# First norm's shift and scale applied per feature, and a new order of the first loads

## The diff under test

The plan has one bank for `ad0` instead of four, and `hT` first. x, the norm's row and the identity are loaded ahead of the adaLN weights, and the other constants between the first and the second piece of the projections' weights. Each adaLN load takes 256 rows of all 2048 columns of a group instead of all rows of 512 columns, two neighbouring rows to a partition; the vector c is laid out to match, and the product accumulates load by load. In the first group the norm without modulation is written to `h` and transposed ahead of the adaLN product, whose start value is now the bias row. The adaLN rows are transposed by four instructions into one bank, from which VectorE takes shift and 1 + scale as columns by feature. The copies of `hT` out of PSUM, half on VectorE and half on ScalarE, apply them. The small products `convT` and `rel` stand behind the first two pieces (`qk`), and `ada_t` of the other two groups begins with the new function `ada_rows_t`.

```diff
-    for name, n in (("ag0", 1), ("ad0", 4), ("hT", 4), ("convT", 1), ("rel", 1), ("qk", 4), ("dq", 6), ("v", 2), ("z", 2), ("ab", 1),
+    for name, n in (("hT", 4), ("ag0", 1), ("ad0", 1), ("qk", 4), ("convT", 1), ("rel", 1), ("dq", 6), ("v", 2), ("z", 2), ("ab", 1),
...
         def ada_loads(g):
-            for j in range(4 * g, 4 * g + 4):
-                load1(CH, A["w_ada"][0, :, j * CH:(j + 1) * CH], (f"ag{g}", 0))
+
+            for a in range(4):
+                loads1.append((split(slot(len(loads1) % RING), 2),
+                               A["w_ada"][0, 2 * P * a:2 * P * (a + 1), 4 * CH * g:4 * CH * (g + 1)]
+                               .rearrange("(p k) n -> p k n", k=2), (f"ag{g}", 0)))
...
-        def ada_t(pe, g):
+        def ada_rows_t(pe, g):
 
             pe.wait_ge(*B.room(f"ag{g}"))
-            rows, ws = B.bank(f"ag{g}"), []
-            for i in range(4):
-                w, landed = w1_slot(ada_at[g] + i)
-                pe.wait_ge(*landed)
-                ws.append(split(w, KT))
-            for k in range(KT):
-                for i in range(4):
-                    pe.matmul(rows[32 * i:32 * i + 32, :], silu_c[:, k, :], ws[i][:, k, :], start=(k == 0), stop=False)
-            if g == 0:
-                pe.wait_ge(S["x_in"], 3 * 16)
+            rows = B.bank(f"ag{g}")
             for i in range(4):
                 j = 4 * g + i
-                ins = pe.matmul(rows[32 * i:32 * i + 32, :], ident[0:12, j:j + 1].to_broadcast([12, 32]), badr[0:12, :],
-                                start=False, stop=True)
+                pe.matmul(rows[32 * i:32 * i + 32, :], ident[0:12, j:j + 1].to_broadcast([12, 32]), badr[0:12, :],
+                          start=True, stop=False)
+            for a in range(4):
+                w, landed = w1_slot(ada_at[g] + a)
+                pe.wait_ge(*landed)
+                for k in range(2):
+                    for i in range(4):
+                        ins = pe.matmul(rows[32 * i:32 * i + 32, :], silu_c[:, 2 * a + k, :],
+                                        split(w, 2)[:, k, i * CH:(i + 1) * CH], start=False, stop=(a == 3 and k == 1))
             ins.then_inc(B.full(f"ag{g}"), 1)
+
+        def ada_t(pe, g):
+            ada_rows_t(pe, g)
...
+            for dst2, src2 in ((x[:, :, :], A["x"][0].rearrange("(t p) n -> p t n", p=P)),
+                               (normw[0][:], A["norm1_w"][0].partition_broadcast(P)), (ident, consts[:, 0:P])):
+                sp.dma_start(dst2, src2).then_inc(S["x_in"], 16)
             for n, (dst, src, _) in enumerate(loads1):
-                if n == 4:
-
-                    for dst2, src2 in ((con[:], consts), (x[:, :, :], A["x"][0].rearrange("(t p) n -> p t n", p=P)),
-                                       (normw[0][:], A["norm1_w"][0].partition_broadcast(P))):
-                        sp.dma_start(dst2, src2).then_inc(S["x_in"], 16)
+                if n == 5:
+                    sp.dma_start(con[:, P:], consts[:, P:]).then_inc(S["con_in"], 16)
...
-            modulate(v, then, 0, 0, ("ad0", 3), 1)
+            v.wait_ge(S["rs"], 1)
+            for tt in range(TT):
+                v.scalar_tensor_tensor(out=h[:, tt, :], in0=x[:, tt, :], scalar=rs[:, tt:tt + 1], in1=normw[0][:],
+                                       op0=ALU.mult, op1=ALU.mult).then_inc(S["h_new"], 1)
+            v.wait_ge(*B.ready("ad0"))
+            turned = B.bank("ad0")[:].rearrange("p (b i r) -> p i b r", b=4, i=4)[:, :, :, 0]
+            v.tensor_copy(shift_c, turned[:, 0:2, :])
+            v.tensor_scalar(scale_c, turned[:, 2:4, :], 1.0, None, ALU.add).then_inc(B.free("ad0"), 1)
+            v.wait_ge(*B.taken("ad0"))
+            for j in (1, 3):
+                v.wait_ge(*B.ready("hT", j))
+                for i in range(2):
+                    k = 2 * j + i
+                    ins = v.tensor_scalar(hT[:, k, :], bview(B.bank("hT", j), 2)[:, i, :], scale_c[:, k // 4, k % 4:k % 4 + 1],
+                                          shift_c[:, k // 4, k % 4:k % 4 + 1], ALU.mult, ALU.add)
+                ins.then_inc(B.free("hT", j), 1)
...
-            ada_s(act, 0)
-            out_of_psum(act, "hT", 4, lambda j: hT[:, 2 * j:2 * j + 2, :].rearrange("p a b -> p (a b)"))
+            ada_rows_s(act, 0)
+            act.wait_ge(*B.taken("ad0"))
+            for j in (0, 2):
+                act.wait_ge(*B.ready("hT", j))
+                for i in range(2):
+                    k = 2 * j + i
+                    ins = act.activation(hT[:, k, :], bview(B.bank("hT", j), 2)[:, i, :], ACT.Identity,
+                                         scale=scale_c[:, k // 4, k % 4:k % 4 + 1], bias=shift_c[:, k // 4, k % 4:k % 4 + 1])
+                ins.then_inc(B.free("hT", j), 1)
+            out_of_psum(act, "qk", 4, lambda j: qkT[:, 2 * j:2 * j + 2, :].rearrange("p a b -> p (a b)"))
...
         def _(pe):
+            pe.wait_ge(S["x_in"], 3 * 16)
+            pe.wait_ge(S["h_new"], 2)
+            to_features(pe, B, "hT", lambda k, tt: h[:, tt, k * P:(k + 1) * P])
             pe.wait_ge(S["first_in"], 2 * 16)
             pe.wait_ge(S["cs"], 1)
-            ada_t(pe, 0)
-            pe.wait_ge(S["h_new"], 2)
-            to_features(pe, B, "hT", lambda k, tt: h[:, tt, k * P:(k + 1) * P])
-            pe.wait_ge(S["small_in"], 8 * 16)
-            pe.wait_ge(*B.room("convT"))
-            pe.transpose(B.bank("convT")[:, 0:48], convrow[0:48, :], ident[0:48, 0:48]).then_inc(B.full("convT"), 1)
-            pe.wait_ge(*B.room("rel"))
-            pe.matmul(B.bank("rel")[0:8, :], thin[0:32, 0:8], c("bucket", 32), start=True, stop=True)\
-              .then_inc(B.full("rel"), 1)
+            ada_rows_t(pe, 0)
+            pe.wait_ge(*B.taken("ag0"))
+            pe.wait_ge(*B.room("ad0"))
+            for b in range(4):
+                ins = pe.transpose(B.bank("ad0")[:, b * P:(b + 1) * P], ada_rows[:, b * P:(b + 1) * P], ident)
+            ins.then_inc(B.full("ad0"), 1)
             for j in range(4):
                 pe.wait_ge(*B.taken("hT", j))
             n = in_at
             for nm, per in (("qk", 2), ("qk", 2), ("dq", 2), ("dq", 2), ("dq", 2)):
+                if n == in_at + 2:
+                    pe.wait_ge(S["con_in"], 16)
+                    pe.wait_ge(S["small_in"], 8 * 16)
+                    pe.wait_ge(*B.room("convT"))
+                    pe.transpose(B.bank("convT")[:, 0:48], convrow[0:48, :], ident[0:48, 0:48]).then_inc(B.full("convT"), 1)
+                    pe.wait_ge(*B.room("rel"))
+                    pe.matmul(B.bank("rel")[0:8, :], thin[0:32, 0:8], c("bucket", 32), start=True, stop=True)\
+                      .then_inc(B.full("rel"), 1)
```

More of the change, by code:

```diff
@@ L223 @@
 FLAGS = [
-    "first_in", "x_in", "small_in",
+    "first_in", "x_in", "con_in", "small_in", "mod_c",
     "init",
@@ L331, in build_program @@
         c_col, cs_e, cs_d, cs_r = tiny(8), tiny(8), tiny(8), tiny(8)
+        shift_c, scale_c = split(tiny(8), 2), split(tiny(8), 2)
         alog, dtb, nega = tiny(4), tiny(4), tiny(4)
@@ L366, in load1 @@
             at = slot(len(loads1) % RING)[:, 0:KT * width]
-            loads1.append((split(at, KT), source, reader))
+            loads1.append((split(at, KT), source.rearrange("(k p) n -> p k n", p=P), reader))
         def ada_loads(g):
-            for j in range(4 * g, 4 * g + 4):
-                load1(CH, A["w_ada"][0, :, j * CH:(j + 1) * CH], (f"ag{g}", 0))
+            for a in range(4):
+                loads1.append((split(slot(len(loads1) % RING), 2),
+                               A["w_ada"][0, 2 * P * a:2 * P * (a + 1), 4 * CH * g:4 * CH * (g + 1)]
+                               .rearrange("(p k) n -> p k n", k=2), (f"ag{g}", 0)))
         ada_loads(0)
@@ L450, in ada_t, with ada_rows_s, ada_s @@
                           stop=True).then_inc(B.full(f"ad{g}", i), 1)
-        def ada_s(act, g):
+        def ada_rows_s(act, g):
             act.wait_ge(*B.ready(f"ag{g}"))
             act.activation(ada_rows, B.bank(f"ag{g}")[:], ACT.Copy).then_inc(B.free(f"ag{g}"), 1)
+        def ada_s(act, g):
+            ada_rows_s(act, g)
             for i in range(4):
@@ L2072, in _ @@
         def _(sp):
-            sp.dma_start(c_col, A["c"][0].rearrange("(k p) -> p k", p=P), allow_slow_non_contiguous=True).then_inc(S["first_in"], 16)
+            sp.dma_start(split(c_col, 4), A["c"][0].rearrange("(a p k) -> p a k", a=4, p=P), allow_slow_non_contiguous=True)\
+              .then_inc(S["first_in"], 16)
             sp.dma_start(badr[0:12, :], A["b_ada"][0].rearrange("(a n) -> a n", n=CH)).then_inc(S["first_in"], 16)
+            for dst2, src2 in ((x[:, :, :], A["x"][0].rearrange("(t p) n -> p t n", p=P)),
+                               (normw[0][:], A["norm1_w"][0].partition_broadcast(P)), (ident, consts[:, 0:P])):
+                sp.dma_start(dst2, src2).then_inc(S["x_in"], 16)
             for n, (dst, src, _) in enumerate(loads1):
-                if n == 4:
```

(8 more changed lines are left out.)

## The program it belongs to

```python
cond = jax.nn.silu(c)
mod = cond @ w_ada[l] + b_ada[l]                 # 1024 x 6144
shift1, scale1, gate1, shift2, scale2, gate2 = jnp.split(mod, 6, axis=-1)
h = modulate(x, norm1_w[l], shift1, scale1)      # rms_norm(x, w) * (1 + scale) + shift
x = x + gate1[:, None, :] * hybrid_mixer(h, w_in[l], ...)
h = modulate(x, norm2_w[l], shift2, scale2)
x = x + gate2[:, None, :] * routed_moe(h, w_router[l], ...)
```

## Baseline

| what | value |
|---|---|
| time, median of three runs | 2377.09 us (2377.02 to 2380.0) |
| the profiled execution's own time | 2381.04 us |
| its span in the trace | 2379.2 us |
| TensorE busy | 2181.5 us, 92% of the span |
| VectorE busy | 873.3 us, 37% |
| ScalarE busy | 334.9 us, 14% |
| DMA, mean | 254 GB/s over the span |
| chain that ended last | TensorE 57%, DMA 28%, issue 8%, VectorE 5%, ScalarE 2% |

### Profiler output for the unedited kernel

One profiled execution on the slowest core, in us unless ns is written; L12 is line 12 of the kernel. 1 busy time (PEld: TensorE's weight loads), 2 busy tenths in 40 slices (PEclk: granted clock), 3 DMA queues, 4 the chain that ended last, 5 costly groups with the idle time before them and its releaser, 6 DMA issues.

```text
span 2379.2 us, 22669 instructions
## 1 busy us (share of the span) xinstructions
PE 2181.5 (92%) x9267; PEld 1135.0 (48%) x9267; DVE 873.3 (37%) x1322; ACT 334.9 (14%) x712; POOL 44.4 (2%) x25
## 2 busy tenths in 40 slices
PE   4997869999999999999999899888999899889999
PEld 2856743333333333333333544547874544538873
DVE  1355432332322233222222166414650265414550
ACT  1123110100000000000000222202110212201210
POOL 0000100000000000000000010000000010000000
PEclk9997969999999999999999999999999999999999
DMA  9456049999999999999999633234431642133440
GB/s 365 164 203 257 1 131 379 427 429 429 428 428 429 429 428 428 429 429 429 428 428 395 219 127 106 90 106 139 145 143 52 221 159 99 60 120 112 154 165 36
DMA packets 142088, 603.32 MB, mean 254 GB/s; under 512 B 9662, under 2 KB 65998, under 8 KB 116426
## 3 DMA queue, kind: packets, MB, share of 16 engines
q1 hardware_dynamic: 142026, 602.43, 63.9%
HBM read 601.34 MB, written 3.16 MB: 254 GB/s over the span
## 4 chain that ended last, share of the span: by engine, by line
PE 57%; DMA 28%; issue 8%; DVE 5%; ACT 2%; POOL 1%; SPq 0%; POOLq 0%; DVEq 0%
DMA ring<-in_w_dram 27%; PE bank L575 17%; PE bank L1236 11%; PE bank L583 10%; PE bank L2061 6%; PE bank L782 2%; PE bank L1978 2%; PE bank L567 1%; PE bank L2305 1%; DMA ring<-in_w_ada_dram 1%; PE bank L1217 1%; PE bank L1283 1%; PE bank L545 1%; PE bank L526 1%; POOL arena L1575 0%
## 5 line engine op out<-in xcount | busy, mean ns | idle before, releaser
L1236 PE MATMUL bank<-ring,arena 128*64 128x512 f32 x3168 | 706.3, 596 | 38.3 <-DMA ring<-in_w_dram 36.9
L1236 PEld LDWEIGHTS bank<-ring,arena 128*64 128x64 f32 x3168 | 217.9, 137 | 518.4 <-issue 417.4
L575 PE MATMUL bank<-hTbuf,ring 128*128 128x256 f32 x1856 | 401.8, 379 | 3.6 <-ACT hTbuf L1813 3.6
L575 PEld LDWEIGHTS bank<-hTbuf,ring 128*128 128x128 f32 x1856 | 352.2, 190 | 53.0 <-issue 5.4
L991 DVE TENSOR_SCALAR arena<-bank 128x512 f32<-128x512 f32 x33 | 22.8, 692 | 431.2 <-PE bank L1236 431.2
L2061 PE MATMUL bank<-ring 128*128 128x512 f32 x352 | 151.4, 592 | 0.0
L583 PE MATMUL bank<-ring,hTbuf 128*128 128x512 f32 (+2 forms) x384 | 151.2, 554 | 0.0
L1775 DVE SCALAR_TENSOR_TENSOR arena<-bank,arena 128x254 f32<-128x254 f32 (+1 forms) x176 | 76.7, 477 | 125.6 <-ACT arena L1907 124.1
L1978 PE MATMUL bank<-ring,hTbuf 128*128 128x512 f32 x256 | 115.6, 605 | 0.0
L995 DVE RECIPROCAL arena<-arena 128x512 f32<-128x512 f32 x33 | 110.6, 3353 | 1.1
L583 PEld LDWEIGHTS bank<-ring,hTbuf 128*128 128x128 f32 x384 | 72.6, 190 | 75.1 <-issue 71.8
(11 more groups left out here) (361 smaller groups left out, 1718.6 us busy)
## 6 DMA issues: line engine op xcount, KB each, us to landing
ring<-in_w_dram SPq DMA_DIRECT2D x198, 2048.0 KB, 24.1
ring<-in_w_up_dram SPq DMA_DIRECT2D x44, 1024.0 KB, 6.6
ring<-in_w_in_dram SPq DMA_DIRECT2D x21, 2048.0 KB, 8.0
ring<-in_w_ada_dram SPq DMA_DIRECT2D x12, 2048.0 KB, 8.4
ring<-in_w_down_dram SPq DMA_DIRECT2D x10, 2048.0 KB, 7.7
ring<-in_w_out_dram SPq DMA_DIRECT2D x6, 2048.0 KB, 8.8
ring<-in_w_in_dram SPq DMA_DIRECT2D x4, 1024.0 KB, 13.3
ring<-in_w_proj_a_dram SPq DMA_DIRECT2D x2, 2048.0 KB, 7.8
```

The costliest lines, as they stand in the source:

```text
L575: ins = pe.matmul(B.bank(name, j)[:, i * T:(i + 1) * T], w[:, k, (first + i) * P:(first + i + 1) * P], hT[:, k, :], start=(k == 0), stop=( ...
L1236: ins = pe.matmul(bank[g * SLOTS:(g + 1) * SLOTS, :], lhsT, rhs[:, g * CH:(g + 1) * CH], start=start, stop=stop)
```

## Forecast, written ahead of the run

The prediction took one serial chain until 53.4 us as the bound. Starting the first projection at 37.1 us gains 16.3 us, less 1.2 for two small products leaves 15: 2362 us, range 2356 to 2369.

## Measured

Run time stayed within half a per cent, down by 0.47%.

Over 20 executions each, the kernel took 2370.55 us (median; 2361.91 to 2378.11) against 2381.05 us before (2376.67 to 2388.62). The ratio is 0.9953, 95% interval 0.9942 to 0.9964. It became faster, by 10.5 us of median. The first number of 2377.09 us, from three executions, lay at the low end of what the kernel before does; its profiled execution, at 2381.04 us, did not.

A forecast was written before the change was run, and what follows sets the result against it.

The forecast's parts named there:

- later stages shift whole: After the first input projection: later stages wait on the serial chain, so the 15 us gained there should reach the end.
- the level from which the lead was subtracted: Whole kernel: the time before the change, 2377.09 us, from which 15 us were taken to reach 2362 us.
- The start: First input projection: begins at 37.1 us in place of 53.4, 16.3 us earlier.
- the old rate of 387 GB/s: adaLN weight loads: 8.4 MB at this rate, with 1.6 MB (4.2 us) in front, land near 30.4 us.
- Behind the landing: Between last adaLN piece and first projection: matmuls 2.5, copy 0.6, transposes 0.9, tiny copies 0.5, wide copies 1.9, handovers 0.3 us.
- a microsecond or two: Start of the first projection: the amount that goes back if TensorE's clock is low when it begins.
- the sum: Up to the first projection: landing near 30.4 us plus the work behind it gives 37.1 us; 15 us remain gained.
- The moved products: Two small products moved behind the second projection: still to be done, they take 1.2 us off the 16.3 us.
- A lead of 15 us: After the first projections: what remains of the 16.3 us earlier start once the two small products (1.2 us) are counted.
- The strongest counter case: Later stages: PSUM banks rotated by three places wait for slower readers, over 20 us lost, 2384 us; slower given 0.03.

## Afterwards

### Why the prediction was wrong in its range, and right in its direction

The main cause of the measured gain, 10.5 us, is that less work stands between the last adaLN weight and the first input projection. That projection began at 34.99 us in place of 53.44. With the modulation put back along the free axis it began at 47.12 us and the kernel was no faster than before (2384.94 against 2382.73 us). With the weights put back into pieces by columns it began at 44.91 us and the kernel took 2379.67 us, 9.1 more than the change. Both parts are needed. The gain came out smaller than forecast because two steps failed: that later stages shift whole, and the level from which the lead was subtracted.

- The start was forecast at 37.1 us and came at 35.0. The weights landed at 29.1 us in place of 30.4: the forecast took the old rate of 387 GB/s, read between 12 and 20 us, and the rows of 8 KB came at 428 there; around it 9.1 MB took 1498 packets, where 8.7 MB had taken 4134. With columns put back the rate between 12 and 20 us was 387 GB/s again. Behind the landing stood 5.9 us in place of the forecast 6.7. The Trainium skill, "DMA: Bandwidth & Descriptors", section "Why small descriptors are slow (HBM only)", tells of a fixed overhead for each packet; these traces agree in direction (387 GB/s with the many packets, 428 with the few).
- The clock at the start of the projection was allowed "a microsecond or two", which the sum did not subtract. It cost 2.8: 128 products took 30.54 us where 27.8 is their time at the upper level. The moved products cost 1.1, as forecast.
- A lead of 15 us was forecast and 14.4 was there at the first token-major product, 15.25 at the end of the mixer. Up to there the sum held, in part by luck: the start came 2.1 us early, and the clock took 2.8 that the sum had left out.
- The step of the mechanism that failed is "later stages wait on this chain and should shift whole". They do wait on it, and the long stretch bound by expert loads moved as one (11.2 us of lead at its beginning, 10.8 at its end). But the lead shrank where TensorE starts anew after short work: by 4.0 us between the end of the mixer and the third expert and by 5.7 in the second block. That was no chance of one execution: from the last product of the mixer (the second with w_out) to the end, four traces with the new loads and modulation took 2091.7 to 2092.2 us, where the kernel before took 2082.0 in its one trace. In a trace nearer to the median (2369.78 us, the change with twelve more transposes ahead of the first projection) the lead had grown to 21.0 us at the end of the mixer, and 11.3 of it came through. Of the 15 us, 10.5 arrived in the medians.
- What took it are stretches at a low granted clock, not the banks. In the profiled execution the last 9 us before the first expert ran at 0.50, where before it was 0.72; the second block's first product ran at 0.86 in place of 1.00 and took 16.41 us in place of 14.05. Banks put back to their old places left the durations as they were (15.9 and 15.3 us for the first two experts); an execution with the new banks, and with fillers ahead of the experts (transposes whose result is overwritten) that did not hold the clock, had 15.06 and 13.88, those of the kernel before. Over the executions time falls by about 1.5 us for each 0.001 of mean clock, in both kernels. The two lines of fit at 0.966 give 2383.7 and 2370.2 us, 13.4 apart. Executions of the changed program lie between 2361.9 and 2378.2 us, at mean clocks from 0.970 to 0.961. The Trainium skill, "TensorE: Matmul & The Clock Gate", section "What's actually happening", calls the number of products at the lower clock "run-variable" in one and the same kernel; these executions agree, as their mean clocks differ.
- The other half of the miss is the level. The forecast subtracted from 2377.09 us, the median of three executions that happened to lie low, although the profiled one stood on record at 2381.04; 20 of the same kernel gave 2381.05, and 34 later ones 2383. That is 4.0 of the 8.5 us between 2362 and 2370.55, and the 4.5 us of lead that did not arrive are the rest. A forecast of 15 us less from 2381 would have been 2366.
- The strongest counter case, waits for rotated banks, did not come: with three unused banks at the head of the plan, so that everything later lies where it lay before, the kernel took 2371.37 us, as the change does.

What stays open: why the low stretches fall where they do. About 10 us were lost behind the mixer in all four traces with the new loads and modulation, 3.4 in one with fillers before the experts, and nothing in the one with the modulation put back, so the schedule has a part in it; which part was not tested, and no run held the clock up through a whole stretch. The mean clock was 0.9653 over 26 executions of the change and 0.9660 over 34 of before, which is 1 us by the slopes, and 0.9624 in ten with the modulation put back. Both traces of the changed kernel are of long executions (2375.91 and 2377.27 us), so where its short ones gain is open too.

### What to carry to other kernels

A scale and shift by feature belong at the copy out of a transpose, where they are two per-partition scalars: then the norm and the transposes need not wait for the product that makes them. Cut a weight along the contracted dimension, so that only the last piece's share of the product stands behind the last byte. Count a lead at the end of the kernel and over many executions, since stretches in which TensorE waits on small work can give some of it back, as about 10 us were here, and three executions say little of the level (2377.09 us here, where 20 gave 2381.05).

### What the runs showed of the hardware that was not expected

The spread of one program over its executions, 16 us here, is larger than the gain, and it goes with the mean granted clock (correlation -0.91). One idle gap of 2.6 us ahead of a long run of products was followed by 5 us at half rate (12 products in place of 23.7), while a gap of 2.3 us, in the execution with twelve more transposes in front of it, was followed by none.
